# Later places in the step plan for four kinds of small TensorE units in an eight-core decoder layer

## The edit

In the first half of each head pair's second pass (H == 0) the K transposes come one step later: KT 4 to 7 from 7, 9, 11, 14 to 8, 10, 12, 15. SN goes from 4 to 6 steps behind its SH, SP of each of the 16 groups from 1 to 2 steps behind its "ex" piece, and the two output units of the sample tokens from 9 to 12 steps behind the last item of mixer B. No instruction is added or taken away.

```diff
             if H == 0:
-                where = [("V", 4, 4), ("K", 4, 5), ("V", 5, 6), ("KT", 4, 7), ("K", 5, 7), ("V", 6, 8), ("KT", 5, 9), ("K", 6, 9), ("V", 7, 10),
-                         ("KT", 6, 11), ("K", 7, 12), ("KT", 7, 14)]
+                where = [("V", 4, 4), ("K", 4, 5), ("V", 5, 6), ("K", 5, 7), ("KT", 4, 8), ("V", 6, 8), ("K", 6, 9), ("KT", 5, 10), ("V", 7, 10),
+                         ("KT", 6, 12), ("K", 7, 12), ("KT", 7, 15)]
...
         piece(at + 3, "new", j)
-        unit(at + 4, "SN", j, 0, 0)
+        unit(at + 6, "SN", j, 0, 0)
...
         piece(item[3 * g + 2] + 1, "ex", g)
-        unit(item[3 * g + 2] + 2, "SP", g // 4, g, 0)
+        unit(item[3 * g + 2] + 3, "SP", g // 4, g, 0)
...
     for n in range(2):
-        unit(item[15] + 9, "O", 0, 8, n)
+        unit(item[15] + 12, "O", 0, 8, n)
```

## The program it belongs to

```python
def _sample_layer(x, kv_a_cache, kv_b_cache, w_in, sinks, w_o, ln_g, ln_b):
    qa, ka, va, ga, qb, kb, vb, gb = _project(x, pos, w_in)       # rotary on q and k
    new_a = jnp.stack([ka, va], axis=2)
    all_a = jnp.concatenate([kv_a_cache.astype(new_a.dtype), new_a], axis=1)
    parts = [_strided_partial(qa[:, :, :, None], all_a, buf_a, d) for _, d in DILATED_CONFIGS]
    oa = _merge(parts)          # sum of P times V over 129 rows each, over the sum of the denominators
    ...
    y = _output(x, oa, ob, ga, gb, w_o, ln_g, ln_b)               # LayerNorm(ALPHA * x + mix @ w_o)
```

## The kernel as it stood

| | kernel before |
|---|---|
| median of 3 runs (lowest to highest) | 1043.99 us (1040.58 to 1054.91) |
| the profiled execution's own time | 1049.77 us |
| its span, slowest core (3) | 1048.2 us |
| spans of the other cores | 1019.3 to 1038.6 us |
| mean granted TensorE clock, core 3 | 0.908 |
| busy on core 3: PE, DVE, ACT | 828.8, 649.3, 586.9 us |
| chain that ended last, by engine | PE 46%, DMA 17%, DVE 12%, issue 11%, ACT 7% |

### Profiler output for the unedited kernel

One profiled execution on the slowest core, in us unless ns is written; L12 is line 12 of the kernel. 1 busy time (PEld: TensorE's weight loads), 2 busy tenths in 40 slices (PEclk: granted clock), 3 DMA queues, 4 the chain that ended last, 5 costly groups with the idle time before them and its releaser, 6 DMA issues.

```text
span 1048.2 us, 25050 instructions; the slowest of 8 cores (1019.3 to 1048.2 us)
## 1 busy us (share of the span) xinstructions
PE 828.8 (79%) x8788; PEld 481.9 (46%) x8788; DVE 649.3 (62%) x1314; ACT 586.9 (56%) x934; POOL 50.9 (5%) x78
## 2 busy tenths in 40 slices
PE   2678679879789898787897975799898958888765
PEld 1555446536546556465564542444444424343322
DVE  1436355666675766668465652458758668786686
ACT  0344157647556674576768644556757526555562
POOL 1000000111000110010000000000000000000000
PEclk9989889969989898899798988899999978889888
DMA  9877734668674876664550337217343656433443
GB/s 149 144 134 158 141 74 72 109 136 127 173 127 81 156 139 152 128 117 108 112 148 16 79 58 197 57 46 196 92 131 103 155 129 176 110 114 100 140 134 131
DMA packets 139510, 127.06 MB, mean 121 GB/s; under 512 B 63244, under 2 KB 119836, under 8 KB 137468
## 3 DMA queue, kind: packets, MB, share of 16 engines
q1 hardware_dynamic: 108764, 100.58, 35.2%
q0 software_dynamic: 30624, 24.88, 18.5%
HBM read 111.55 MB, written 37.83 MB: 143 GB/s over the span
## 4 chain that ended last, share of the span: by engine, by line
PE 46%; DMA 17%; DVE 12%; issue 11%; ACT 7%; SPq 6%; DVEq 1%; ACTq 0%; POOL 0%; POOLq 0%
PE ps_u L851 15%; PE ps_u L863 10%; PE ps_u L858 7%; PE scores L887 4%; PE ps_o L925 4%; DMA arena<-ca 3%; PE ps_d L941 3%; DMA t_v<-arena 3%; DMA arena<-arena 2%; ACT arena L1059 2%; DMA arena<-wA 2%; SPq L1578 2%; DMA pkva<-arena 2%; DMA arena<-c_CS 2%; DMA arena<-t_rotb 1%
## 5 line engine op out<-in xcount | busy, mean ns | idle before, releaser
L851 PE MATMUL ps_u<-xT_sb,arena 128*128 128x512 bf16 x1024 | 263.6, 404 | 40.3 <-DMA xT_sb<-xT 16.0
L1059 ACT ACTIVATE arena<-scores 128x1024 bf16<-128x1024 f32 (+1 forms) x236 | 238.2, 1016 | 90.8 <-PE scores L887 89.7
L1373 DVE TENSOR_TENSOR arena<-arena 128x1024 bf16<-128x1024 bf16 (+1 forms) x236 | 160.3, 683 | 114.5 <-ACT arena L1059 113.1
L863 PE MATMUL ps_u<-arena,xT_sb 128*128 128x128 bf16 x2560 | 167.1, 227 | 27.8 <-DVE arena L1199 16.9
L863 PEld LDWEIGHTS ps_u<-arena,xT_sb 128*128 128x128 bf16 x2560 | 155.1, 102 | 40.9 <-issue 36.7
L851 PEld LDWEIGHTS ps_u<-xT_sb,arena 128*128 128x128 bf16 x1024 | 97.1, 102 | 161.4 <-issue 76.4
L887 PE MATMUL scores<-arena 64*128 64x128 bf16 (+1 forms) x1616 | 111.7, 256 | 50.4 <-DMA arena<-t_rotb 37.5
L858 PE MATMUL ps_u<-arena 128*128 128x512 bf16 x512 | 125.2, 397 | 20.0 <-DVE arena L1431 11.4
L925 PE MATMUL ps_o<-arena 128*64 128x128 bf16 (+1 forms) x1616 | 102.4, 244 | 30.0 <-DVE arena L1389 14.6
L1048 ACT COPY arena<-ps_u 128x512 f32<-128x512 f32 x64 | 37.6, 587 | 126.9 <-PE ps_u L851 122.9
L887 PEld LDWEIGHTS scores<-arena 64*128 64x128 bf16 x1616 | 58.7, 115 | 102.0 <-issue 101.1
(11 more groups left out here) (149 smaller groups left out, 773.1 us busy)
## 6 DMA issues: line engine op xcount, KB each, us to landing
arena<-ca SPq DMA_DIRECT2D x48, 256.0 KB, 6.6
arena<-x SPq DMA_DIRECT2D x21, 512.0 KB, 5.6
y<-arena SPq DMA_DIRECT2D x21, 512.0 KB, 3.5
xT_sb<-xT POOLq DMA_DIRECT2D x8, 1024.0 KB, 11.7
pkva<-arena SPq DMA_DIRECT2D x32, 256.0 KB, 4.3
arena<-t_v SPq DMA_DIRECT2D x15, 512.0 KB, 5.6
arena<-ca POOLq DMA_DIRECT2D x48, 128.0 KB, 6.8
xT_sb<-x SPq DMA_DIRECT2D x11, 512.0 KB, 5.2
```

What stands on the lines that cost most here:

```text
L851: mm = e.matmul(bank[:, :], lhsT=w[:, kc, c:c + 128], rhs=rhs, start=(kc == 0), stop=(kc == 7))
L863: mm = e.matmul(bank[:, r * 128:(r + 1) * 128], lhsT=xT[:, T, kc, r * 128:(r + 1) * 128], rhs=w[:, kc, c:c + 128], start=(kc == 0), stop=( ...
L1059: e.activation(out=pT[i % 3][:, :, lo:], in_=scores[i % 2][:, :, lo:], func=AF.Exp, scale=0.125).then_inc(m_ex.sem, 1)
L1373: e.tensor_tensor(out=p, in0=p, in1=m, op=ALU.mult).then_inc(m_mk.sem, 1)
```

## On the chip

Run time went up by 0.8%.

The changed kernel is slower, though by less than 2%: the ratio of its time to the kernel before is 1.008, 95% interval 1.0058 to 1.0102 (20 runs each; medians 1050.39 and 1041.08 us, the latter now over more runs). In three of its executions, up to 1087.39 us, one die ran at a lower clock; the ratios leave such executions out, the medians hold them.

What follows compares the result with a forecast made beforehand. No engine is full in roughly the first half; TensorE stalls behind unready units at the front of its order. Of 31.6 us of waits about 14 come back and 9 reach the end: 1044.0 - 9 = 1035 us, range 1022 to 1047.

Steps and rivals of the forecast that it cites:

- the sentence that they had no wait and that their move should bring nothing: Sample tokens' output units at the end: no TensorE wait ahead of them, so moving them gains nothing.
- 31.6 us of waits leave the lines of the moved units: First half, TensorE: waits ahead of K transposes, sample P times V and new tokens' transposes; the change can remove all 31.6 us.
- 14 us back, 9 of them at the end: Of 31.6 us removed, about 14 us come back, including half of 9.1 and 7.9 us; 9 us reach the end.
- what is lost again further on: Part of the 14 us lost later, where cache loads or VectorE end P times V waits; 9 us remain.
- The way to the other side: Later transposes hold VectorE's K copy, later sample unit cache V buffers: 5 us per first half, 1059 us; over 2% slower 0.03.

## Looking back

### Why the prediction was wrong

I forecast 1035 us, 0.9% faster, in a range of 1022 to 1047. The kernel took 1.008 (1.0058 to 1.0102) of the time before, 1050.39 us against 1041.08: slower, not faster.

**Main cause: the two output units of the sample tokens.** These units were placed three steps later in TensorE's order. The step that failed was the sentence that they had no wait and that their move should bring nothing; it cost 0.6% by itself, and without it no loss was left. With them put back alone the kernel took 0.9992 (0.9966 to 1.0019) of the time before; with them alone moved, 1.0061 (1.0030 to 1.0093). VectorE does one mask product in each of the 236 steps, numbered from 0, and I bound stages by their starts, as means over the 8 cores. From that of step 228 to the end, a core took 79.0 to 81.4 us before and 84.6 to 90.5 us after. I had looked only at whether TensorE waits ahead of the moved unit. What matters is what the unit's end releases. Its store had been the one behind which the Sync queue loaded the x rows for the last output pair of tile 6. Three steps later, that load went out behind a later store, and VectorE stood 3.8 to 6.1 us for it on all eight cores. With this load alone issued early the tail fell from 86.8 to 82.9 us and the time to 1.0027 (0.9995 to 1.0060). The other 2 us fit the sample pair's two LayerNorm passes of 1.27 us each, which moved close ahead of VectorE's last mix; that part is read from the traces, not isolated by a run.

**31.6 us of waits leave the lines of the moved units: right, as far as it went.** The waits of TensorE that I had summed on the slowest core (9.1, 7.9, 7.8 and 6.8 us, ahead of the K transposes, the sample tokens' P times V and the new tokens' transposes) were gone after. But other waits took their place. Over all eight cores, before step 228, these rows went from 28.2 us to none, and TensorE's waits in all only from 179.1 to 177.9: P times V waited 10.6 us more, the projections 13.2 more, and the sample P times V 4.6 more behind other things than the exp, mostly for its PSUM bank.

**14 us back, 9 of them at the end: wrong in size.** The three moves of the first part (K transposes, new tokens' transposes, sample P times V), without the output units, measured 0.9992, about 1 us gained, with an interval from 3.5 us gained to 2.0 us lost. The 9 us that I had taken lie outside it. The term that was mis-sized is what is lost again further on: I took 5 of 14 us for it, and only about 1 us of the 14 reached the end. Steps 12 to 15 took 3.8 us less after, steps 15 to 19 took 5.5 us more; steps 51 to 55 took 4.6 us more. One stretch kept its gain, 6.6 us in steps 86 to 105; it went against these losses and 1.8 us more in steps 55 to 86. Where time was lost, TensorE had got on earlier and then stood at the front of the same line: a unit behind ScalarE's read-out of K, which waits until the K rows before it are written out from the one buffer there is. TensorE's wait there went from 3.1 to 5.4 us in steps 15 to 19, and a wait of 6.7 us of the same kind came up in steps 51 to 55, where 2.9 us of wait ahead of the transposes had been.

**The way to the other side named part of this.** I had said that the later sample P times V holds the buffers of the cached V rows a step longer and that the stretches with the moved transposes pay for it. That was seen, by a way that I had not followed: GpSimd's cache load waits for that unit, and a 1 MB weight load stands behind it in the same queue. It went out 8.7 us after the mask product of step 43 where it had been 4.7, and ran beside small stores of Q rows on which the Sync queue waited 7.4 us instead of 3.2; so the K write came late, 27.5 us after that mask product instead of 25.3. With new-token transposes and sample P times V alone moved the kernel took 1.0045 (1.0021 to 1.0069); with the weight load put ahead of the cache load besides, 0.9984 (0.9954 to 1.0015), and steps 51 to 55 fell from 22.1 to 15.7 us (17.1 in the kernel before). The load's order alone on the kernel before was not measured, so how much of this undoes the loss and how much is a gain of its own is open. The stores of 64 KB landed in 5.2 to 9.0 us over the eight cores with the load behind, and in 2.2 to 4.0 us with it ahead. The Trainium skill, page "DMA: Bandwidth & Descriptors", section "Issuing engines are not separate DMA queues", says that DMAs started by scalar, sync or gpsimd run on the same 16 DMA engines and interleave. By that rule a load from GpSimd's queue can hold up a store from Sync's, and these traces agree: on the slowest cores 8.1 us to landing beside the weight load, 3.2 us without it.

**Left open.** The K transposes alone measured 0.9995 (0.9958 to 1.0033), so neither a gain nor a loss of theirs is shown. Why they and the sample units (new tokens' transposes and sample P times V) together (0.9992) came out a little better than the sample units alone (1.0045) is not settled either. The two intervals just miss each other (0.9966 to 1.0019 and 1.0021 to 1.0069). Part of it lies in steps 55 to 86, at 94.3 us with both and 96.7 us with the sample units alone, where a projection waits 3.0 us for VectorE's reading of a sample P times V and 0.1 us with both (a K transpose then waits 0.9 us for it), and in steps 86 to 98, at 42.2 and 43.9 us. The loss of the sample units alone stands on the run times: their profiled execution, at 1039.93 us the quickest of its twelve, has the mean span of the kernel before (1032.1 against 1031.9 us), so its trace shows the loss of steps 51 to 55 but not one of the whole. What the other 2 us of the tail are is open too, as said above.

### What to carry to other kernels

When a unit is moved in a static order, follow not only what it waits for but what its completion releases: the store behind it, the load behind that store, and whatever else lies behind in the queue that waits. A wait taken from the front of one engine's order is worth only what can run up to the next fixed point, here the K write; look for that point before summing waits. For a change below 1%, compare stages over all cores: the tail's 6 us stood clear of the spread, while the slowest core of the one profiled execution pointed the other way. Check a stage also against a kernel that is the same up to there: two such executions differed by 4.8 us at step 228.

### What the runs showed that I had not expected

Stores of 64 KB took 3.2 us to land or 8.1 us, where a 1 MB load from another queue had gone out about 12 or 6 us ahead of them; the load itself took 7.9 or 14.8 us. A cache load of three transfers had gone out 8.7 us ahead in both, so it does not make the difference. VectorE's LayerNorm passes over 16 partitions by 1024 took 1.27 us, as long as those over 128 partitions (1.28 us), so the sample tokens' small share of the data is no small share of VectorE's time.
